# Experts' weights of an MoE decoder layer: 4 MB and 2 MB loads with 32 KB and 16 KB rows in place of 1 MB loads with 8 KB rows

**Profile.** The page is one execution under the profiler, slowest core; times in us unless marked ns, Lnnn a source line. Parts: engine busy times, 40 slices in busy tenths (PEclk is TensorE's granted clock), DMA queues, the critical chain, the costliest instruction groups (busy, mean ns, idle before and its releaser), DMA issues.

```text
span 1436.1 us, 23569 instructions
## 1 busy us (share of the span) xinstructions
PE 1107.1 (77%) x9906; PEld 791.0 (55%) x9906; DVE 483.3 (34%) x822; ACT 287.4 (20%) x480; POOL 89.2 (6%) x85
## 2 busy tenths in 40 slices
PE   8999999999996775676586576567658657656996
PEld 7999999999853431342252243134225224223996
DVE  7766665444330311220131031122113103112874
ACT  6445454333110000000000000000000000002561
POOL 3100000044200000000000000000000000000011
PEclk8999999999998898797798888879779879888998
DMA  9744544566699999999999999999999999999521
GB/s 359 296 158 159 180 158 165 194 254 233 249 392 421 421 421 421 421 423 421 422 421 422 422 422 422 421 422 422 422 422 422 422 421 423 421 423 421 211 87 59
DMA packets 70549, 491.69 MB, mean 342 GB/s; under 512 B 7979, under 2 KB 10171, under 8 KB 11740
## 3 DMA queue, kind: packets, MB, share of 16 engines
q1 hardware_dynamic: 69724, 488.78, 83.9%
q0 software_dynamic: 768, 2.10, 0.5%
HBM read 488.72 MB, written 5.27 MB: 344 GB/s over the span
## 4 chain that ended last, share of the span: by engine, by line
PE 50%; DMA 40%; SPq 4%; DVE 3%; issue 2%; ACT 1%; DVEq 0%; POOL 0%; POOLq 0%; ACTq 0%
DMA ring_y<-in_w 21%; DMA ring_u<-in_w 11%; DMA ring_a<-in_w 7%; PE bank L1420 7%; PE bank L1486 6%; PE bank L1218 5%; PE bank L1220 5%; PE bank L1219 5%; PE bank L1472 5%; SPq L503 4%; PE bank L1458 3%; PE bank L1409 3%; PE bank L1291 2%; PE bank L1292 2%; PE bank L1293 2%
## 5 line engine op out<-in xcount | busy, mean ns | idle before, releaser
L1420 PE MATMUL bank<-ring_a,tokT 128*32 128x256 f32 x2048 | 162.8, 475 | 116.2 <-DMA ring_a<-in_w 116.2
L1420 PEld LDWEIGHTS bank<-ring_a,tokT 128*32 128x32 f32 x2048 | 83.0, 131 | 197.4 <-issue 177.2
L1218 PE MATMUL bank<-uhi,whi 128*128 128x256 f32 x608 | 175.1, 288 | 0.0
L1220 PE MATMUL bank<-uhi,wlo 128*128 128x256 f32 x608 | 172.0, 283 | 0.0
L1219 PE MATMUL bank<-ulo,whi 128*128 128x256 f32 x608 | 171.9, 283 | 0.0
L810 DVE TENSOR_TENSOR wlo<-ring_a,whi 128x2048 fp32r<-128x2048 f32 x71 | 167.5, 2368 | 10.3 <-ACT whi L636 10.1
L1090 DVE TENSOR_SCALAR work<-work 128x128 f32<-128x128 f32 x32 | 7.3, 227 | 445.8 <-ACT work L734 445.8
L636 ACT CAST whi<-ring_a 128x2048 fp32r<-128x2048 f32 x71 | 134.9, 1906 | 68.9 <-DMA ring_a<-in_w_out 39.9
L734 ACT ACTIVATE work<-bank 128x128 f32<-128x128 f32 x32 | 8.9, 277 | 615.6 <-PE bank L1420 615.6
L1219 PEld LDWEIGHTS bank<-ulo,whi 128*128 128x128 f32 x608 | 116.5, 192 | 0.0
L1218 PEld LDWEIGHTS bank<-uhi,whi 128*128 128x128 f32 x608 | 116.5, 192 | 0.0
(11 more groups left out here) (202 smaller groups left out, 1432.1 us busy)
## 6 DMA issues: line engine op xcount, KB each, us to landing
ring_a<-in_w SPq DMA_DIRECT2D x192, 1024.0 KB, 26.5
ring_u<-in_w SPq DMA_DIRECT2D x96, 1024.0 KB, 26.0
ring_y<-in_w SPq DMA_DIRECT2D x96, 1024.0 KB, 26.9
ring_a<-in_w_in SPq DMA_DIRECT2D x40, 1024.0 KB, 4.9
ring_a<-in_w_out SPq DMA_DIRECT2D x16, 1024.0 KB, 4.8
ring_a<-in_w_gate SPq DMA_DIRECT2D x16, 1024.0 KB, 13.8
bias_rows<-bias_row SPq DMA_DIRECT2D x1, 3072.0 KB, 15.0
h<-in_xT SPq DMA_DIRECT2D x2, 1024.0 KB, 7.3
```

Source lines behind the costliest of these rows:

```text
L1218: mm(o, hi[:, k, :], uhi[:, k, :], start=k == 0, stop=False)
L1220: last = mm(o, lo[:, k, :], uhi[:, k, :], start=False, stop=k == KT - 1)
L1420: last = mm(bank[x % 2][SLOTS * j:SLOTS * (j + 1), 0:2 * P] .rearrange("p (m f) -> p m f", m=2), tokT[:, 4 * quarter + k, SLOTS * x:SLOTS ...
```

**Old kernel.**

- time, median of 3 runs: 1438.45 us (1436.14 to 1439.81)
- the profiled execution: 1437.85 us, span 1436.1 us
- TensorE matmul busy: 1107.1 us (77%)
- VectorE, ScalarE busy: 483.3 us (34%), 287.4 us (20%)
- granted TensorE clock, mean: 0.893
- all DMA: 491.69 MB, 70549 packets, mean 342 GB/s
- experts' weights: 384 loads of 1024.0 KB; 26.0 to 26.9 us from issue to landing
- loads of the input projection: 40 of 1024.0 KB; 4.9 us from issue to landing

**Task.**

```python
D_MODEL, SEQ, N_GROUPS, EXPERTS_PER_GROUP, TOP_E, D_EXPERT = 2048, 256, 4, 8, 2, 512
# w1, w3: (1, 32, 2048, 512) float32; w2: (1, 32, 512, 2048) float32
h = h + jnp.concatenate([ya, yb, yc], axis=-1) @ w_out[i]
h = h + hier_moe(rms_norm(h, g_ffn[i]), w_group[i], w_expert[i], w1[i], w3[i], w2[i])
h = h + jax.nn.sigmoid(rms_norm(h, g_ple[i]) @ w_ple_gate[i]) * (p[i] @ w_ple_proj[i])
...
# inside hier_moe, for the tokens sent to expert e
    def expert_block(args):
        toks, e = args
        xb = xf[toks]
        hdn = jax.nn.silu(xb @ w1[e]) * (xb @ w3[e])
        return hdn @ w2[e]
```

**Modification.** The host lays w1 and w3 out as one array `w13` of two halves for each expert, each half 4 MB with rows of 32 KB (two quarters of w1 and w3 interleaved as the slots want them), and w2 as two halves of 2 MB with rows of 16 KB. The kernel loads an expert in four loads (4, 4, 2 and 2 slots) in place of twelve. A load now waits for the last of its slots to be free, at the head of the stage as in the loop, and TensorE waits once for a load instead of once for a slot. Sizes and order of the matmuls, the ring of 16 MB and the counting of `ring_used` stay.

```diff
@@ -54,6 +54,12 @@
 FILLS_X = 12
 FILLS_IT = QUAD * FILLS_X
 REL = 3 * P
+
+
+LOADS = [(0, 4), (4, 4), (8, 2), (10, 2)]
+assert all(sum(n for _k, n in LOADS[:i]) == k for i, (k, n) in enumerate(LOADS)) and sum(LOADS[-1]) == FILLS_X
+LOADS_IT = [(x * FILLS_X + k, n) for x in range(QUAD) for k, n in LOADS]
+LOADS_AT = [[k for k, _n in LOADS_IT if k % RING == pos] for pos in range(RING)]
 
 C_ID, C_BEFORE, C_ONES, C_SLOT = (i * P for i in range(4))
 C_IG = 4 * P
@@ -430,8 +436,7 @@
         out_ready = sem("out_ready")
         out_stored = sem("out_stored")
 
-        w1, w3 = (A[n][0].rearrange("e (p t) f -> e p (t f)", t=KT) for n in ("w1", "w3"))
-        w2 = A["w2"]
+        w13, w2 = A["w13"], A["w2"]
 
         def dense_block(n):
             if n < N_PROJ:
@@ -444,13 +449,15 @@
             if n < N_HEAD:
                 eng.wait_ge(slot_loaded[4 + s], 16 * (fills_before(s, 0, n) + 1))
             else:
-                eng.wait_ge(slot_loaded[4 + s],
-                            turns + 16 * (fills_before(s, 0, N_HEAD) + fills_before(s, N_HEAD, n) + 1))
-
-        def fill_landed(pos):
-
+                of_experts = 16 * len(LOADS_AT[4 + s])
+                eng.wait_ge(slot_loaded[4 + s], (turns * of_experts if of_experts else 0)
+                            + 16 * (fills_before(s, 0, N_HEAD) + fills_before(s, N_HEAD, n) + 1))
+
+        def fill_landed(eng, fill, it):
+
+            pos = fill % RING
             head = fills_before(pos - 4, 0, N_HEAD) if 4 <= pos < 12 else 0
-            return 16 * (head + 1)
+            eng.wait_ge(slot_loaded[pos], it * (16 * len(LOADS_AT[pos])) + 16 * (head + LOADS_AT[pos].index(fill) + 1))
 
         def block_done(eng, n):
 
@@ -490,24 +497,26 @@
             sp.dma_start(bias_rows, bias_row.unsqueeze(1).broadcast_to([HEADS, P, REL])).then_inc(rows_spread, 16)
             fill_dense(7)
 
-            def fill_expert(e, k, turns=None):
+            def load_expert(e, k, n, turns=None):
+
                 x, part = divmod(k, FILLS_X)
                 if part < 8:
-                    src = (w1, w3)[part % 2][e + x][:, (part // 2) * SLOT:(part // 2 + 1) * SLOT]
+                    src = w13[e + x, part // n]
                 else:
-                    src = w2[e + x, part - 8]
+                    src = w2[e + x, (part - 8) // n]
                 if turns is not None:
-                    sp.wait_ge(ring_used, turns + (k + 1))
+                    sp.wait_ge(ring_used, turns + (k + n))
                 elif k >= RING:
-                    sp.wait_ge(ring_used, k + 1)
-                sp.dma_start(slots(k), src).then_inc(slot_loaded[k % RING], 16)
+                    sp.wait_ge(ring_used, k + n)
+                sp.dma_start(slots(k, n), src).then_inc(slot_loaded[k % RING], 16)
 
             for n in range(8, N_HEAD):
                 if n == NARROW + 4:
 
                     block_done(sp, N_PROJ - 1)
-                    for k in range(4):
-                        fill_expert(0, k)
+                    for k, many in LOADS_IT:
+                        if k < 4:
+                            load_expert(0, k, many)
                     sp.wait_ge(y_ready, HEADS)
                     sp.dma_start(w_ple[:, :, :, :], A["w_ple"].rearrange("p (m k c) -> p m k c", m=KT, k=2))\
                         .then_inc(ple_loaded, 16)
@@ -515,25 +524,26 @@
                 block_done(sp, max(m for m in range(n) if slot_no(m) == slot_no(n)))
                 fill_dense(n)
                 if n == NARROW + 4:
-                    for k in range(4, 8):
-                        block_done(sp, NARROW - 8 + k)
-                        fill_expert(0, k)
-            for k in range(8, 12):
-                block_done(sp, N_HEAD - 12 + k)
-                fill_expert(0, k)
-            for k in range(12, FILLS_IT):
-                fill_expert(0, k)
+                    for k, many in LOADS_IT:
+                        if 4 <= k < 8:
+                            block_done(sp, NARROW - 8 + k + many - 1)
+                            load_expert(0, k, many)
+            for k, many in LOADS_IT:
+                if 8 <= k < 12:
+                    block_done(sp, N_HEAD - 12 + k + many - 1)
+                if k >= 8:
+                    load_expert(0, k, many)
             with sp.Fori(1, BLOCKS) as b:
-                for k in range(FILLS_IT):
-                    fill_expert(b * QUAD, k, b * FILLS_IT)
+                for k, many in LOADS_IT:
+                    load_expert(b * QUAD, k, many, b * FILLS_IT)
 
             sp.wait_ge(rounds_known, 1)
             rounds = sp.value_load(rounds_i[0:1, 0:1], min_val=1, max_val=MAX_ROUNDS)
             with sp.If(rounds > 1):
                 with sp.Fori(BLOCKS, rounds * BLOCKS, BLOCKS) as r:
                     with sp.Fori(0, BLOCKS) as b:
-                        for k in range(FILLS_IT):
-                            fill_expert(b * QUAD, k, (r + b) * FILLS_IT)
+                        for k, many in LOADS_IT:
+                            load_expert(b * QUAD, k, many, (r + b) * FILLS_IT)
             for j in range(KT):
                 if j < 8:
                     sp.wait_ge(ring_used, rounds * (BLOCKS * FILLS_IT) + (4 + j + 1))
@@ -750,7 +760,7 @@
                 four_experts(it, False)
 
 
-            turns = rounds * (BLOCKS * FILLS_IT)
+            turns = rounds * BLOCKS
 
             def split_h(i):
                 act.wait_ge(scatter_taken, rounds * (BLOCKS * 8) + (i + 1))
@@ -1394,12 +1404,10 @@
                 last.then_inc(ple_filled, 1)
 
 
-            def slot_here(fill, turns):
-                pos = fill % RING
-                pe.wait_ge(slot_loaded[pos], turns + (fill_landed(pos) + 16 * (fill // RING)))
-
             def four_experts(it, first):
-                turns = it * FILLS_IT
+                def slot_here(fill):
+                    if any(fill == k for k, _n in LOADS_IT):
+                        fill_landed(pe, fill, it)
 
                 def gather(i):
                     if i >= 2:
@@ -1412,8 +1420,7 @@
 
                 def w13_quarter(x, quarter):
                     fill = x * FILLS_X + 2 * quarter
-                    slot_here(fill, turns)
-                    slot_here(fill + 1, turns)
+                    slot_here(fill)
                     w = slots(fill, 2).rearrange("p (m k f) -> p k m f", m=2, k=4)
                     for k in range(4):
                         for j in range(QUAD):
@@ -1544,9 +1551,14 @@
 
 def lay_out(inputs):
 
-    a = {n: np.ascontiguousarray(inputs[n]) for n in ("w1", "w3", "rel_bias")}
-    a["w2"] = np.ascontiguousarray(inputs["w2"][0].reshape(EXPERTS, JT, P, P, KT).transpose(0, 1, 2, 4, 3))\
-        .reshape(EXPERTS, JT, P, D)
+    a = {n: np.ascontiguousarray(inputs[n]) for n in ("rel_bias",)}
+
+    quarters = LOADS[0][1] // 2
+    w13 = np.stack([inputs[n][0].reshape(EXPERTS, P, 4 // quarters, quarters, SLOT) for n in ("w1", "w3")], axis=4)
+    a["w13"] = np.ascontiguousarray(w13.transpose(0, 2, 1, 3, 4, 5)).reshape(EXPERTS, 4 // quarters, P, -1)
+    rows = LOADS[-1][1]
+    w2 = inputs["w2"][0].reshape(EXPERTS, JT // rows, rows, P, P, KT)
+    a["w2"] = np.ascontiguousarray(w2.transpose(0, 1, 3, 2, 5, 4)).reshape(EXPERTS, JT // rows, P, rows * D)
     a["xT"] = np.ascontiguousarray(inputs["x"][0].reshape(S, P, KT).transpose(1, 2, 0)).reshape(P, KT * S)
     a["pT"] = np.ascontiguousarray(inputs["p"][0, 0].reshape(S, 2, P).transpose(2, 1, 0)).reshape(P, 2 * S)
     vec = np.zeros((P, V_END), np.float32)
```

**Outcome.** New time over old: 0.991, so faster.

The kernel after the change took 1425.78 us (median; 1424.27 to 1427.74), the kernel before 1438.96 us (1436.14 to 1439.81) beside it: ratio 0.991, 95% interval 0.9897 to 0.9924, so 13.2 us faster. The profiled execution after took 1427.74 us, its span was 1425.9 us, and the mean granted TensorE clock was 0.894 (0.893 before), so the gain does not come from a faster TensorE clock.

The account below looks back on a forecast made before the run. The prediction took the DMA engines, full at 422 GB/s from about 390 to 1320 us, to bound the kernel. It summed -8 (rate) + 4 (head) + 2 (tail) = -2 us, giving 1436 us, range 1424 to 1446.

Parts of the forecast that it names:

- main term: Middle of the expert stage: fewer rows and loads let the DMA engines go faster, counted as 8 us won.
- What bounds the stage: From about 390 to 1320 us full DMA engines at 422 GB/s bind; only faster engines can win.
- The rate: Expert stage: a third of the loads and rows saves 16 us at about 429 GB/s, or nothing; 8 us taken.
- the full case: Expert stage: two thirds of the gap to 433 GB/s goes, giving about 429 GB/s and 16 us less.
- two mechanisms: Expert stage: packets or loads cost time beyond their bytes, up to 16 us won; or bytes alone set 422 GB/s, nothing.
- The head: Stage start: fills 16 to 19 wait for the second quarter, at 400.6 us; stream about 4 us behind.
- The tail: Stage end: w13's last half leaves 64 matmuls instead of 32 before the activation; 2 us lost, w2 taking 5.33 us anyway.
- The edges together: Both ends of the expert stage: 4 us lost at the head and 2 us at the tail.
- No holes in the loop: Between the edges: the 16-slot ring leaves 12 MB, 30 us, in flight while a 4 MB load is used; no holes.

**Why the prediction was right in its range and mis-sized in its main term.**

The main cause of the measured 13.2 us is the length of the rows. In the middle of the expert stage all 16 DMA engines are full, and moved 421.8 GB/s with rows of 8 KB, 428.5 with rows of 16 KB, and 430.6 with the mix of 32 and 16 KB rows of the changed kernel. Small loads of 1 MB with the long rows took 1425.8 us at 431 GB/s; large loads of 4 and 2 MB cut into 8 KB rows took 1443.0 us at 422 GB/s. The number of loads, their size and their layout in HBM made no difference to the rate that these runs can show.

The forecast was 1436 us, likeliest case, in a range of 1424 to 1446; 1425.8 lies in it, near its lower end.

- **What bounds the stage.** The forecast said that the DMA engines bind it and that a gain could only come from the engines going faster. That held: the engines were busy before and after, and between 440 and 1270 us TensorE sat idle for loads ahead of its w13 matmuls for 178.5 us before (105.4, 39.8 and 33.3 on the ring's three parts) and 196.9 us after (115.3, 42.7 and 38.9). The forecast took TensorE's waiting from the DMA view of 600 to 1200 us, which shows the rate alone; the lines view shows the waiting.
- **The rate, the mis-sized term.** The forecast saw up to 16 us if two thirds of the gap to 433 GB/s closed and nothing if bytes alone set the 422, and took the middle, 8 us. The 433 was an assumption that no row supported. The 16 us is on the high side too: at 2.485 us for each load of 1 MB and 2.444 at 429 GB/s, 370 of them save 15 us. The measured rate is 430.6 GB/s, a little above the 429 of the full case. Rows alone, at equal waits and equal loads of 1 MB, are worth 16.6 us (1442.4 against 1425.8). So the middle between two mechanisms was half of the one that is real, and this step is 8.6 us of the 11.2 us between the sum of -2 us and the measured -13.2. No row of the profile before isolates the price of a packet, as nearly all of its bytes came in rows of one length; the two mechanisms had to be told apart by a run.
- **The head.** The forecast said that fills 16 to 19 would be released after the second quarter instead of the first and that the stream would fall 4 us behind. The mechanism is what the trace shows: the engines stand idle from about 398 to 404 us. In bytes the profiled execution was 6.8 us behind, more than forecast, as the fills were released at 403.4 and not at 400.6: TensorE's first quarter ran at a granted clock of 0.50 (3.64 us against 1.93), and the gather ahead of it took 2.94 us against 2.02. A kernel with only the coarse waits, 1 MB loads and 8 KB rows released them at 401.5 and was 2.4 MB or 5.6 us behind in its trace (11.48 against 13.84 MB from 360 to 410 us). It was 5.2 us slower in the profiled execution and 3.3 us by its median. With 2 MB loads throughout, fills 8 to 11 started as late as in the changed kernel but fills 16 and 17 were released behind the first quarter, and nothing was lost by 410 us (13.86 MB): the release is the cause.
- **The tail.** The forecast counted 2 us for 64 matmuls behind the last landing of w13 instead of 32. They took 2.0 us more (5.34 against 3.38), but the w2 matmuls took 1.7 us less (3.64 against 5.33): before, the first of them ran at a granted clock of 0.52, and after, all of them at 1.00. The forecast had called the 5.33 us fixed and partly paced by loads; in the trace the low clock made them long, with 1.97 of 2.00 us and 1.50 of 1.50 us busy. Measured: 12.0 against 11.7 us from that landing to the end of w2, so 0.3 us. The forecast did not count on the clock, and it does not always give the time back: of the four kernels traced with 64 matmuls there, three took 11.7 to 12.0 us for this stretch, and one, with large loads of 8 KB rows, 13.4 (its w2 took 4.88 us).
- **The edges together.** 6 us were forecast, 3.3 us measured by the medians with the coarse waits alone. With the rows' 16.6 us this gives -13.3 us, and -13.2 were measured. The forecast's two errors, 8.6 us too little gain and 2.7 us too much loss, both made its time too high.
- **No holes in the loop.** The forecast expected that a ring of 16 slots covers a 4 MB load in use. It does: in every stretch of 15 us between 600 and 1200 us after the change the engines moved 418 to 443 GB/s.

What a row costs follows from the three rates. 1 MB is 65,536 bytes for each engine, in 8 rows of 8 KB, 4 of 16 KB, or, in the mix of the change, 2.67 on average. It took 2.486, 2.447 and 2.435 us. From 8 rows to 2.67 that is 51 ns, or 9.5 ns a row; from 8 to 4 it is 39 ns, or 9.7 ns a row. The small packet that each load adds for each engine shows no cost: with 1293 instead of 3858 of them in 600 us the rate was the same to 0.1 MB in 253. Carried on to no rows at all, the line gives 2.410 us for 1 MB, 435.1 GB/s, an estimate. The Trainium skill, DMA: Bandwidth & Descriptors, section Where 436 GB/s comes from, puts the ceiling of the 16 ports at 435.2 GB/s. The line through this case's rates ends at 435.1, which agrees. The same page, in Why small descriptors are slow, tells of a fixed overhead for each packet. The rates of this case agree that a row costs something beyond its bytes: the 9.5 ns for each row of 8 KB were 3% of the engines' time, and longer rows gave 2% of rate.

What stays open: where in the engine the 9.5 ns go, and whether rows beyond 32 KB would follow the same line. Why the kernel with the coarse waits alone lost 3.3 us by its median, where its one trace lost 5.6 us of stream at the head, is open too; in the traces of the four kernels that release fill 16 behind the second quarter, the granted clock from 392 to 396 us was 0.50, 0.81, 0.82 and 1.00, so one trace of each does not fix the price.

**What to carry to other kernels.**

When a stage is bound by full DMA engines, count the packets of the data in the trace and not only the loads: with long contiguous rows laid out by the host, 8 KB to 16 KB gave 1.6% more rate and a mix of 16 and 32 KB 2.1%, while the size of a load changed nothing in the rate. A coarse load is paid for where the ring starts up, since it waits for its last slot; make the rows long, but release them as finely as the first use allows (2 MB loads with 16 KB rows had no such price and took 1426.6 us against 1425.8). Where two mechanisms would give 16 us and 0 us, say which of them the sum stands on, since neither gives the middle.

**What the runs showed of the hardware.**

Each row of 8 to 32 KB costs an engine about 9.5 ns beyond its bytes, and a load's own small packet nothing that can be seen (253.17 MB in 600 us with 1293 of them, 253.09 MB with 3860). Loads of every fourth partition (32 rows of 32 KB each) streamed as fast as loads of all 128 (258.44 and 258.36 MB in 600 us). TensorE's granted clock weighed as much at the tail as the number of matmuls: behind a run of 64 matmuls in 5.34 us the w2 matmuls ran at 1.00 (3.64 us), behind one of 32 in 3.38 us they began at 0.52 (5.33 us). That is no rule: in another kernel of this case, behind 64 matmuls in 5.35 us, they began at 0.50 and took 4.88 us.
